# A mixture-of-experts layer: 56 in place of 64 streamed token places for an expert and 256-token group

### Which function is being tuned?

```python
h = rms_norm(x, g_ffn)                                      # (B, S, 2048)
grp_prob = softmax(t @ w_router_group)                      # 4 groups, top 1
sel_logits = the four expert logits of the chosen group     # top 2 of them
w = g_p * (e_p / sum(e_p))
combine = sum(one_hot(expert_id, 16) * w)                   # (tokens, 16)
hid = silu(einsum('td,edf->tef', t, w_gate_e)) * einsum('td,edf->tef', t, w_up_e)   # f = 512
out = einsum('tef,efd->td', hid * combine[:, :, None], w_down_e)
x = x + out
```

### Which lines change?

The number of places that are used falls to 56, while P, `hid` and the one-hot transposes keep their layout of 64 places (SLOTS). P's last 8 places never match a position, and the gather matmuls skip them (224 columns in place of 256). X is packed, so that gate and up matmuls have 224 columns too; silu works on 2 x 224 columns, and the product to `hid` is made by two instructions of 224 elements in place of one of 512. The 8 unused places of `hid` are set to zero once. Down, one-hot transposes and combines are as before. The flag is raised by more than 56 tokens.

```diff
-CAP = 64
+SLOTS, CAP = 64, 56
@@
-    c["iota"] = np.broadcast_to(np.arange(1, CAP + 1, dtype=np.float32), (128, CAP)).astype(NPBF)
+    slot = np.arange(1, SLOTS + 1, dtype=np.float32)
+    c["iota"] = np.broadcast_to(np.where(slot <= CAP, slot, -1.0), (128, SLOTS)).astype(NPBF)
@@
-    X = R3.alloc([128, 16, 1024], BF16, at=off_X)
+    X = R3.alloc([128, 16, 16 * CAP], BF16, at=off_X)
@@
+    def gathered(b):
+        return psum[:, b * 512:(b + 2) * 512].rearrange("p (t c) -> p t c", c=256)[:, :, 0:4 * CAP].rearrange("p t (e s) -> p e t s", s=CAP)
+
+    def live(v):
+        return v.rearrange("p (f c) -> p f c", c=256)[:, :, 0:4 * CAP]
@@ tensor_routed, gather
-                        r = e.matmul(PS(bank, c0, c0 + 256), lhsT=h2[:, t, k * 128:(k + 1) * 128], rhs=P[:, t, :],
+                        r = e.matmul(PS(bank, c0, c0 + 4 * CAP), lhsT=h2[:, t, k * 128:(k + 1) * 128],
+                                     rhs=P[:, t, :].rearrange("p (e s) -> p e s", s=SLOTS)[:, :, 0:CAP],
@@ tensor_routed, gateup
-                    r = e.matmul(PS(bank, f * 256, f * 256 + 256), lhsT=Wv[:, k, :], rhs=X[:, k, e4 * 256:(e4 + 1) * 256],
+                    r = e.matmul(PS(bank, f * 256, f * 256 + 4 * CAP), lhsT=Wv[:, k, :], rhs=X[:, k, e4 * 4 * CAP:(e4 + 1) * 4 * CAP],
@@ scalar_routed
-                             in_=psum[:, b * 512:(b + 2) * 512].rearrange("p (t e s) -> p e t s", e=4, s=CAP),
+                             in_=gathered(b),
...
-                e.activation(out=sg[fp], in_=PS(fp * 2), func=AF.Silu).then_inc(sem["silu"], 1)
+                e.activation(out=live(sg[fp]), in_=live(PS(fp * 2)), func=AF.Silu).then_inc(sem["silu"], 1)
@@ vector_routed, onehot (P and iota with SLOTS)
+                    w.wait_ge(sem["route"], ROUTE_ALL)
+                    for h in hid:
+                        e.memset(h.rearrange("p f (t s) -> p f t s", s=SLOTS)[:, :, :, CAP:SLOTS], 0.0)
@@ vector_routed, gather
-                              in_=psum[:, b * 512:(b + 2) * 512].rearrange("p (t e s) -> p e t s", e=4, s=CAP)).then_inc(sem["X_dve"], 1)
+                              in_=gathered(b)).then_inc(sem["X_dve"], 1)
@@ vector_routed, hidden
-                e.tensor_tensor(out=hid[x % 2][:, fp * 2:fp * 2 + 2, :].rearrange("p a b -> p (a b)"), in0=PS(fp * 2 + 1), in1=sg[fp],
-                                op=ALU.mult).then_inc(sem["hid"], 1)
+                for f in range(2):
+                    up, gate = PS(fp * 2 + 1, f * 256, f * 256 + 4 * CAP), sg[fp][:, f * 256:f * 256 + 4 * CAP]
+                    r = e.tensor_tensor(out=hid[x % 2][:, fp * 2 + f, :].rearrange("p (t s) -> p t s", s=SLOTS)[:, :, 0:CAP],
+                                        in0=up.rearrange("p (t s) -> p t s", s=CAP), in1=gate.rearrange("p (t s) -> p t s", s=CAP), op=ALU.mult)
+                r.then_inc(sem["hid"], 1)
```

More of the change, by code:

```diff
@@ L742, in build_program @@
     ustrict_d = din("ustrict", [128, 128], BF16)
-    iota_d = din("iota", [128, CAP], BF16)
+    iota_d = din("iota", [128, SLOTS], BF16)
     gmix_bc = din("gmix_bc", [128, D], F32)
@@ L802, in build_program @@
     ustrict = RC.alloc([128, 128], BF16)
-    iota = RC.alloc([128, CAP], BF16)
+    iota = RC.alloc([128, SLOTS], BF16)
     gcols = RC.alloc([128, 4], F32)
@@ L1711, in vector_routed @@
                 w.wait_ge(sem["onehot_turn"], 2 * G)
-                e.tensor_tensor(out=P.rearrange("p t (e s) -> p t e s", s=CAP),
-                                in0=pos[:, :, G * 4:G * 4 + 4].unsqueeze(3).to_broadcast([128, 8, 4, CAP]),
-                                in1=iota.unsqueeze(1).unsqueeze(1).to_broadcast([128, 8, 4, CAP]), op=ALU.is_equal).then_inc(sem["onehot"], 1)
+                e.tensor_tensor(out=P.rearrange("p t (e s) -> p t e s", s=SLOTS),
+                                in0=pos[:, :, G * 4:G * 4 + 4].unsqueeze(3).to_broadcast([128, 8, 4, SLOTS]),
+                                in1=iota.unsqueeze(1).unsqueeze(1).to_broadcast([128, 8, 4, SLOTS]), op=ALU.is_equal).then_inc(sem["onehot"], 1)
                 if G == 0:
                     vector_route_tail(e, w, done)
+                    w.wait_ge(sem["route"], ROUTE_ALL)
+                    for h in hid:
+                        e.memset(h.rearrange("p f (t s) -> p f t s", s=SLOTS)[:, :, :, CAP:SLOTS], 0.0)
             elif kind == "gather" and s["k"] % 2 == 1:
```

### What does the profiler show before the change?

The page is one execution under the profiler, slowest core; times in us unless marked ns, Lnnn a source line. Parts: engine busy times, 40 slices in busy tenths (PEclk is TensorE's granted clock), DMA queues, the critical chain, the costliest instruction groups (busy, mean ns, idle before and its releaser), DMA issues.

```text
span 1821.1 us, 29556 instructions; the slowest of 8 cores (1800.6 to 1821.1 us)
## 1 busy us (share of the span) xinstructions
PE 1594.5 (88%) x11083; PEld 1033.5 (57%) x11198; DVE 776.7 (43%) x1169; ACT 690.5 (38%) x1156; POOL 143.4 (8%) x282
## 2 busy tenths in 40 slices
PE   1777888899999898899999999997689898998995
PEld 1443455556655665544444448887566666666762
DVE  2754444343333233221121212344436765774675
ACT  3765556555565556711111110233222323323221
POOL 0010202002002100011111000001010010010100
PEclk9998899999999999999999999998799999999998
DMA  9669997997999998768878827235399698797996
GB/s 243 205 99 116 115 118 94 106 120 95 117 113 115 117 117 100 179 115 133 128 116 130 133 39 247 87 116 116 56 226 237 157 212 212 174 224 173 217 238 214
DMA packets 57649, 266.96 MB, mean 147 GB/s; under 512 B 10656, under 2 KB 10912, under 8 KB 49376
## 3 DMA queue, kind: packets, MB, share of 16 engines
q0 software_dynamic: 27168, 152.06, 60.2%
q1 hardware_dynamic: 30336, 112.92, 18.8%
HBM read 408.61 MB, written 73.40 MB: 265 GB/s over the span
## 4 chain that ended last, share of the span: by engine, by line
PE 70%; DVE 15%; issue 7%; ACT 5%; DMA 2%; SPq 1%; DVEq 0%; ACTq 0%; another core or an unknown queue 0%
PE psum L992 12%; PE psum L1119 12%; DVE arena L1757 7%; PE psum L1222 7%; PE psum L1139 6%; PE psum L1125 6%; PE psum L1235 6%; PE psum L1004 6%; PE psum L1099 3%; PE psum L1072 2%; DVE arena L1720 2%; PE psum L1188 2%; PE psum L1159 2%; ACT arena L1322 2%; SPq L1888 1%
## 5 line engine op out<-in xcount | busy, mean ns | idle before, releaser
L992 PE MATMUL psum<-arena 128*128 128x512 bf16 x1031 | 268.4, 396 | 7.5 <-issue 3.4
L1222 PE MATMUL psum<-arena 128*128 128x256 bf16 x2048 | 246.3, 275 | 3.4 <-issue 3.1
L1222 PEld LDWEIGHTS psum<-arena 128*128 128x128 bf16 x2048 | 201.7, 99 | 54.3 <-issue 4.4
L1119 PE MATMUL psum<-arena 128*128 128x512 bf16 x1001 | 224.7, 379 | 1.2
L1362 ACT ACTIVATE arena<-psum 128x512 bf16<-128x512 f32 x320 | 174.2, 571 | 83.1 <-PE psum L1072 66.4
L1119 PEld LDWEIGHTS psum<-arena 128*128 128x128 bf16 x1024 | 100.2, 98 | 120.6
L992 PEld LDWEIGHTS psum<-arena 128*128 128x128 bf16 x1072 | 104.8, 101 | 110.9 <-issue 27.7
L1757 DVE TENSOR_TENSOR arena<-psum,arena 128x1024 f32<-128x1024 f32 x128 | 153.4, 1221 | 6.8 <-DVE arena L1757 0.6
L1517 DVE SCALAR_TENSOR_TENSOR arena<-psum,arena 64x512 bf16<-64x512 f32 (+1 forms) x121 | 90.6, 749 | 147.6 <-ACT arena L1331 146.9
L1235 PE MATMUL psum<-arena 128*128 128x512 bf16 x496 | 120.2, 392 | 22.0 <-DVE arena L1740 7.7
L1446 ACT ACTIVATE arena<-psum,arena 64x512 bf16<-64x512 f32 x128 | 87.3, 682 | 126.1 <-PE psum L1235 125.3
(11 more groups left out here) (164 smaller groups left out, 1811.0 us busy)
## 6 DMA issues: line engine op xcount, KB each, us to landing
wbf<-wexp POOLq DMA_DIRECT2D x108, 512.0 KB, 43.4
arena<-wbf SPq DMA_DIRECT2D x108, 512.0 KB, 11.3
arena<-wexp POOLq DMA_DIRECT2D x84, 512.0 KB, 10.5
arena<-win POOLq DMA_DIRECT2D x58, 512.0 KB, 10.3
arena<-xs SPq DMA_DIRECT2D x24, 1024.0 KB, 8.3
arena<-wobf SPq DMA_DIRECT2D x18, 1024.0 KB, 5.8
wobf<-wo POOLq DMA_DIRECT2D x8, 1024.0 KB, 64.0
arena<-wup POOLq DMA_DIRECT2D x16, 512.0 KB, 13.0
```

What stands on the lines that cost most here:

```text
L992: r = e.matmul(PS(s["bank"], 0, s["width"]), lhsT=wslot[slot][:, k, :], rhs=rhs, start=(k == 0), stop=(k == 15))
L1119: r = e.matmul(PS(bank), lhsT=wt[:, k, :], rhs=hTo[:, k, tl:tl + 512], start=(k == 0), stop=(k == 15))
L1222: r = e.matmul(PS(bank, f * 256, f * 256 + 256), lhsT=Wv[:, k, :], rhs=X[:, k, e4 * 256:(e4 + 1) * 256], start=(k == 0), stop=(k == 15))
```

### How long did it take before?

| | |
|---|---|
| time, median of 3 runs | 1826.21 us (1819.56 to 1827.13) |
| profiled execution, its own time | 1822.96 us |
| span of its slowest core (core 6) | 1821.1 us; all cores 1800.6 to 1821.1 us |
| PE busy | 1594.5 us (88%) |
| PEld busy | 1033.5 us (57%) |
| DVE busy | 776.7 us (43%) |
| ACT busy | 690.5 us (38%) |
| mean granted TensorE clock, core 6 | 0.962 |

### What was predicted before the run?

The prediction took PE to bound odd experts' gate and up, and VectorE the even experts and gathers. It summed 14 + 2 + 7.7 - 2 - 2, about 19 us gained, to 1807 us, 8 times in 10 between 1798 and 1817.

### What happened to the run time?

The kernel now needs 1.0% less time.

| | before | after |
|---|---|---|
| time, median | 1822.68 us (5 runs) | 1804.44 us (5 runs) |
| ratio of the times | | 0.9896, 95% interval 0.9874 to 0.9918 |
| spans of the 8 cores | 1800.6 to 1821.1 us | 1781.1 to 1797.0 us |
| mean granted clock, slowest core | 0.962 | 0.965 |

The kernel became about 1% faster, some 19 us by the ratio, whose interval stays clear of 1. In some executions of every kernel here the cores of one die or of both show a lower granted clock and take up to 11% longer; the ratios leave these out. No flag was raised: the gather, gate and up, and combine lines of the routed path are in the trace, with their full counts.

What follows compares the result with a forecast made beforehand.

Steps and rivals of the forecast that it cites:

- An odd expert's matmuls scale with their columns: Gate and up of eight odd experts: 109 ns per product falls to 95.7, saving 1.7 us each, about 14 us.
- Expert 0 gives 2 us: Gate and up of expert 0, which has no combines either: narrower matmuls gain another 2 us.
- The gathers give 7.7 us: Gather rounds at VectorE's pace: eviction saves about 0.13 us, eight matmuls 0.11, over eight rounds and four groups 7.7 us.
- Even experts give nothing: Seven even experts with sixteen combine additions each: PE's 1.7 us become a wait for VectorE, so no gain.
- The split product and the memsets cost 2 us: Hidden product, 687 ns, becomes two of 224, together perhaps 780 ns, partly on the path at each expert's end: +2 us with memsets.
- The weight streams keep back 2 us: DMA rings, at a share of 1.00 in the odd expert, may keep back 2 us, above all in the first group's experts.
- The dense path: If one expert and group holds over 56 tokens, 6144 products take 1490 us, time about 2,800 us; slower overall had chance 0.04.

### Why was the prediction right, and where its steps missed?

The main cause of the measured 1% (1822.68 to 1804.44 us) is that 2048 gate and up matmuls and 512 gather matmuls stream 224 columns in place of 256, and the gather's evictions copy 896 elements in place of 1024. Seen over all eight cores the routed part fell from 537.0 to 515.6 us. With the gate and up matmuls alone put back at 256 columns only 5.5 us of that were left (time ratio 0.9968, interval 0.9949 to 0.9987); with the gather alone put back 12.1 us were left, by the trace.

The total, forecast at 1807 us, was close. It was reckoned as 19 us under 1826, the median of three runs, from terms that add up to 19.7; five runs put the kernel before at 1822.68. It was close because misses had opposite signs: an entry of nothing that was worth up to 9.6 us and one of -2 that was nothing stood against an entry of -2 that was 12 to 15. That they nearly cancelled was luck. Step by step:

- **An odd expert's matmuls scale with their columns, 14.0 to about 12.3 us, and weight loads are no floor: right.** 128 matmuls take 12.39 us undisturbed, where they took 14.08: 96.8 and 110.0 ns each. The Trainium skill, in "TensorE: Matmul & The Clock Gate", section "Back-to-back issue gap", has a gap of N / 2.4 + 2.5 ns for an isolated matmul at full clock, which is 95.8 and 109.2 ns; the trace agrees within 1 ns, and it does so here in a stream in which each matmul has a weight load of its own.
- **Expert 0 gives 2 us: right,** 16.3 to 14.0 us.
- **The gathers give 7.7 us: right,** 91.9 to 84.2 us. The round of two chunks went from 2.51 to 2.27 us, VectorE's copy from 1.22 to 1.09 and the time to its next start from 1.29 to 1.18.
- **Even experts give nothing, as VectorE's additions pace them: wrong.** VectorE was read as the limit from 24.68 busy of 26.34 us, a stretch that also held some 3 us of the down matmuls before; but TensorE was busy for 25.39 us of it. What sets the pace shows in the distance between starts, read where no slice was late. TensorE needed 1.31 us for a step of 8 gate and up matmuls and the two of a combine. VectorE's additions start 1.13 us apart when their data are ready, though each is recorded at 1.22 us, as they overlap at their ends. So TensorE was the limit. The change took its step to 1.20 us, still above 1.13, and it stayed the limit, though VectorE was now recorded busy for nearly all of the time. Sixteen steps save 1.7 us; 0.3 of it went to waits for VectorE, nearly all behind the hidden product, and a little more on the way into the down section. An even expert gained 1.3 us where no slice was late, and the seven 9.6 us with the one-hot transposes behind three of them; under the real streams they gained 6.3.
- **The split product and the memsets cost 2 us: wrong, they cost next to nothing.** Two products of 224 elements are 382 ns each but 0.68 us together, as one of 512 had been (687 ns); both memsets took 0.31 us. On the price of one the Trainium skill, "VectorE: DVE Perf Modes", in its section on the TRN2 errata, has (N + 151) / 0.96 ns for a float32 tensor_tensor addition: 691 ns for 512 and 391 for 224, and the trace agrees within 2.5% for these products, which write bf16.
- **The weight streams keep back 2 us: the right mechanism at a sixth of its size or less.** With the slices that are cast on their way read from bf16 copies of other slices, so that the experts use other experts' weights at the same amount of work, which cut the share of the DMA engines' time from 91% to 68%, the change was worth some 36 us by time (0.978 / 0.9976 of before) and 36.4 us in the routed part (534.9 to 498.5). With the real streams it was worth 19 by time and 21.3 in the routed part. So the streams keep back 15 us more than they did before the change, by the routed parts. Some 3 us of that are the clock's: in the light run of the kernel before, 17 of 24 down sections behind a gather fell in a lower granted clock and took 8.6 us in place of 6.93, in the three others 3 to 7 of 24. With all of them put at 6.93 us, an estimate from these four traces, the gain with light streams is 34.0 us, the real one 22.1, and the streams keep back 12 us more; they cost the kernel before 5 us and the changed one 17. TensorE's own waits for slices, a mean of 4 us over the eight cores before, 13 after and none with light streams, say the same. The loss is not spread evenly: expert 1 takes 17.1 us before, 18.8 after and 12.4 with light streams, so that the arrival of its weights set its time and the narrower matmuls gave nothing there; expert 15 takes 15.2 in place of 12.4. As the forecast had it, the first group suffers most, by expert 1.

So of the odd experts' 14 us only 6.6 came through, 7 less than forecast, and the even experts gave 6.3 that were not forecast. The forecast was right in its sign, range and gathers, but its split over the experts was not.

The dense path, forecast at about 2,800 us with a chance of a few per cent, was not taken. On these inputs no expert had over 56 tokens in a group of 256. How far from 57 it was isn't measured here, and other inputs can differ.

### What carries over to other kernels?

A busy share near 100% doesn't make an engine the limit, as instructions can overlap at their ends: compare the distance between starts, on the engine that you take for the limit where its inputs are ready (1.13 us here, at 1.22 recorded) and on the one that you are about to relieve (1.31, then 1.20). Where the DMA share stands at 0.9 to 1.0 in the sections that a change shortens, a kernel that loses little to transfers before it (some 5 us) can lose a third or more of the gain to them (12 to 15 of 34 to 36 us), so price the new demand over the shortened time and not by today's waits. What a mean share hides can be had with one run in which only the streams are made lighter.

### What did the runs show of the hardware?

- A transfer that casts float32 to bf16 costs the DMA engines nearly twice as much per byte written as one that copies bf16: 53.1% of their time for 37.19 MB written, against 29.4% for 38.28 MB, from the same queue.
- Matmuls that read their moving operand in four runs of 56 columns out of 64 were as fast as with packed columns, 12.39 us for 128.
- VectorE instructions in a row that do not wait overlap at their ends: two products of 382 ns in 0.68 us, and additions of 1.22 us that start 1.13 us apart.
- The granted clock falls to the lower of its two levels (1.2 GHz) for part of some down sections behind a gather. The rows are a gather and the down section of expert 7 behind it, with light streams, first in the kernel before, then in the changed one: at a mean granted clock of 0.83 and of 1.00. In the gather ahead TensorE was busy for 15.01 of 19.50 us in the first and for 13.88 of 18.00 in the second, so its busy share there does not tell the two apart. Which down sections fall in it differs from core to core, so it is not put down to the change.

```profile
1521.50:1541.00 19.50, 15.01 (x137) 11.46 (x135) 9.16 (x9) 8.19 (x8) 0.00 (x0) 1.00 0.18 54
1541.00:1551.00 10.00, 8.98 (x35) 3.63 (x36) 6.08 (x15) 4.09 (x7) 0.53 (x1) 0.83 0.31 95
```

```profile
1508.00:1526.00 18.00, 13.88 (x141) 11.48 (x138) 8.97 (x10) 7.34 (x8) 0.00 (x0) 1.00 0.22 85
1526.00:1534.00 8.00, 7.45 (x36) 3.39 (x37) 5.73 (x16) 4.21 (x7) 0.53 (x1) 1.00 0.43 129
```
